# Second MLP product as one level of Strassen's scheme, its weight sums made on chip in the first block

### What is the reference?

```python
n1 = rmsnorm(h, g_mix); proj = n1 @ w_in                  # q, k, v, pool input u, gates
a = gqa_block_attention(q, k, v) @ w_attn_up              # 8 heads of 64, 2 kv heads, rotary
p = (pm * pool_scale) @ w_pool_up                         # means over 2, 4, 8, 16 tokens, less the token
h = h + (sig(g_a) * a + sig(g_p) * p) @ w_out
h = h + xo @ w_xo                                         # cross-attention into 256 memory tokens
n3 = rmsnorm(h, g_ffn)
h = h + jnp.square(jax.nn.relu(n3 @ w_ff1)) @ w_ff2       # 1024 -> 4096 -> 1024
return rmsnorm(h, g_final)
```

### What was edited?

With the contraction's 32 chunks in two halves, the 8 output chunks in two halves and the 512 tokens in two halves of 256, FF2 is a 2 x 2 product of blocks. For blocks 1 to 7 it is made in seven products instead of eight (`ff2_quick`): each pairs a sum, a difference or a quarter of the weights with one of the hidden activations H, with matmuls of 256 columns; VectorE adds the products into `h`. The five sums of weights for each of four output chunks (20 units) are made on VectorE in block 0 (`combine`), whose FF2 stays plain (BUILD = (0, 0)), and are stored in scratch. FF2's raw weights are cast in block 0 alone, and 8 of its 16 units are kept. H takes the norm's factor on VectorE in FF1, ahead of the square, instead of after FF2; sums and differences of H are made during FF1. `h` lies in wider tiles, pool sizes change, and the steps of attention and of the second sequence's first tiles get other places (SHARE, TILES).

```diff
+for _i in range(4):
+    for _m in (1, 3, 4, 6, 7):
+        SCRATCH[("FS", _i, _m)] = NSC
+        NSC += 1
...
-        aux.append((attention(*blocks[b]), (f"A{b - 1}", 0.6), (f"F{b - 1}", 0.97)))
+        steps, k = attention(*blocks[b]), 0
+        for n, lo, hi in SHARE:
+            part, k = steps[k:k + n], k + n
+            aux.append((part, (lo[0] + str(b - 1), lo[1]), (hi[0] + str(b - 1), hi[1])))
     for t, (a, b) in enumerate(TILES):
         aux.append((tile(t), a, b))
...
-TILES = ((("A1", 0.5), ("F1", 0.3)), (("F1", 0.3), ("F1", 0.9)), (("A2", 0.5), ("F2", 0.3)), (("F2", 0.3), ("F2", 0.9)))
+SHARE = ((6, ("A", 0.6), ("B", 0.0)), (6, ("B", 0.0), ("F", 0.0)), (6, ("F", 0.0), ("F", 0.53)), (16, ("F", 0.53), ("F", 0.97)))
+TILES = ((("F1", 0.0), ("F1", 0.45)), (("A2", 0.1), ("F2", 0.0)), (("F2", 0.0), ("F2", 0.45)), (("A3", 0.0), ("A3", 0.6)))
...
+PRE = False
...
-LATE.update({("G", i): 1 + i % 2 for i in range(8)})
-LATE.update({(name, i): i % 3 for i in range(16) for name in ("FA", "FB")})
+LATE.update({("G", i): i % 2 for i in range(8)})
+LATE.update({("FA", i): i % 3 for i in range(16)})
+LATE.update({("FB", i): BUILD[i % 4 // 2] for i in range(16)})
...
-        SIZES = dict(W=(10, 2048, BF16), M2=(10, 1024, F32), M1=(32, 512, F32), S1=(52, 512, BF16), KV=(4, 2048, BF16))
+        SIZES = dict(W=(10, 2048, BF16), M2=(14, 1024, F32), M1=(28, 512, F32), S1=(44, 512, BF16), KV=(4, 2048, BF16))
...
+            def hp(j):
+                return ap(c_["h"][j // 2])[:, j % 2 * 512:j % 2 * 512 + 512]
+
+            def hk(j):
+                return [(c_["h"][j // 2], j % 2 * 2 + t) for t in range(2)]
+
...
                            i == 7, [(c_["wb"][i // 2], i % 2), c_["P"][i]]) for i in range(8)], [b])
-                    D(lambda e: e.tensor_tensor(out=ap(h), in0=ap(b), in1=ap(h), op=ALU.add), 512, [b, h], [h])
-                    rounded(j, C_GFFN)
+                    D(lambda e: e.tensor_tensor(out=hp(j), in0=ap(b), in1=hp(j), op=ALU.add), 512, [b] + hk(j), hk(j))
+                    if not PRE:
+                        rounded(j, C_GFFN)
...
+            def hq(x, q, n=1):
+
+                return ap(x).bitcast(BF16)[:, q * 256:(q + n) * 256]
+
             def ff1_step(j):
+                i, hf = j % 16, j // 16
+
                 def f():
                     if j % 2 == 0:
                         c_["wf"] = weight("FA", j // 2)
@@ -1419,97 +1453,203 @@
                     b = V("f1", "D")
                     PE([mm(lambda: ap(b), wsl(w, (j % 2) * 1024 + kc * 128), lambda kc=kc: ap(n[kc]), kc == 0, kc == 7,
                            [(w, j % 2), n[kc]]) for kc in range(8)], [b])
+                    if i not in c_["H"]:
+                        c_["H"][i] = V("H", "M1")
+                    H = c_["H"][i]
+                    keys = [(H, 2 * hf), (H, 2 * hf + 1)]
                     rl = V("rl", "M1")
-                    A(lambda e: e.activation(out=ap(rl), in_=ap(b), func=AF.Relu), 512, True, [b], [rl])
-                    H = V("H", "S1")
-                    o = G.op((("dve", dve_t(512)), ("act", act_t(512, False))), None, [b, rl], [H])
-                    o.fn = lambda e, o=o: (e.tensor_tensor(out=ap(H), in0=ap(b), in1=ap(rl), op=ALU.mult) if o.eng == "dve" else
-                                           e.activation(out=ap(H), in_=ap(rl), func=AF.Square))
-                    c_["H"][j] = H
+                    if PRE:
+                        A(lambda e: e.activation(out=ap(rl), in_=ap(b), func=AF.Relu), 512, True, [b], [rl])
+                        o = G.op((("dve", dve_t(512)), ("act", act_t(512, False))), None, [b, rl], keys)
+                        o.fn = lambda e, o=o: (e.tensor_tensor(out=hq(H, 2 * hf, 2), in0=ap(b), in1=ap(rl), op=ALU.mult)
+                                               if o.eng == "dve" else
+                                               e.activation(out=hq(H, 2 * hf, 2), in_=ap(rl), func=AF.Square))
+                    else:
+                        r = c_["r"]
+                        D(lambda e: e.scalar_tensor_tensor(out=ap(rl), in0=ap(b), scalar=0.0, in1=ap(r), op0=ALU.max, op1=ALU.mult),
+                          512, [b, r], [rl])
+                        A(lambda e: e.activation(out=hq(H, 2 * hf, 2), in_=ap(rl), func=AF.Square), 512, False, [rl], keys)
+                    if hf == 1:
+                        sums(i)
+                        if not plain:
+                            differences(i)
                 return f
 
...
-            def ff2_step(j):
+            plain = [d for d in range(2) if blk <= BUILD[d]]
+            quick = [d for d in range(2) if blk > BUILD[d]]
+
+            def sums(i):
+
+                if not quick:
+                    return
+                H = c_["H"][i]
+                s1 = V("Hs", "S1")
+                c_.setdefault("Hs", {})[i] = s1
+                D(lambda e: e.tensor_tensor(out=ap(s1), in0=hq(H, 0, 2), in1=hq(H, 2, 2), op=ALU.add), 512,
+                  [(H, q) for q in range(4)], [(s1, 0), (s1, 1)], rate=2.0, port=True)
+                if i % 2 == 0:
+                    c_["s3t"] = V("Hd", "S1")
+                s3 = c_["s3t"]
+                c_.setdefault("Hd", {})[i] = (s3, i % 2)
+                D(lambda e: e.tensor_tensor(out=ap(s3)[:, i % 2 * 256:i % 2 * 256 + 256], in0=hq(H, 0), in1=hq(H, 3), op=ALU.add), 256,
+                  [(H, 0), (H, 3)], [(s3, i % 2)], rate=2.0, port=True)
+
+            def differences(i):
+
+                H = c_["H"][i]
+                quarters = lambda: ap(H).bitcast(BF16).rearrange("p (q c) -> p q c", c=256)
+                D(lambda e: e.tensor_tensor(out=quarters()[:, 1:3, :], in0=quarters()[:, 1:3, :], in1=quarters()[:, 0:4:3, :],
+                                            op=ALU.subtract), 512, [(H, q) for q in range(4)], [(H, 1), (H, 2)], rate=2.0, port=True)
+
+            def ff2_plain(jj, out):
+
                 def f():
-                    w = [weight("FB", j), weight("FB", 8 + j)]
-                    h, H, r = c_["h"][j], c_["H"], c_["r"]
+                    if out == 0:
+                        c_["fb"] = [weight("FB", k, keep=k < 4 or k >= 12) for k in (jj, 8 + jj, 4 + jj, 12 + jj)]
+                    w = c_["fb"][2 * out:2 * out + 2]
+                    j = jj + 4 * out
+                    H = c_["H"]
                     b = V("f2", "D")
-                    PE([mm(lambda: ap(b), wsl(w[k // 16], k % 16 * 128), lambda k=k: ap(H[k]), k == 0, k == 31,
-                           [wk(w[k // 16], k % 16 * 128), H[k]]) for k in range(32)], [b])
-                    t = V("f2r", "M1")
-                    D(lambda e: e.tensor_tensor(out=ap(t), in0=ap(b), in1=ap(r), op=ALU.mult), 512, [b, r], [t])
-                    TT(lambda e: e.tensor_tensor(out=ap(h), in0=ap(t), in1=ap(h), op=ALU.add), [t, h], [h])
-                    if j >= 1:
-                        stat_after(j - 1, "s4")
-                    if j == 7:
-                        stat_after(7, "s4")
-                        final()
+                    PE([mm(lambda: ap(b), wsl(w[k // 16], k % 16 * 128), lambda k=k: hq(H[k % 16], k // 16 * 2, 2), k == 0, k == 31,
+                           [wk(w[k // 16], k % 16 * 128)] + [(H[k % 16], k // 16 * 2 + q) for q in range(2)]) for k in range(32)], [b])
+                    D(lambda e: e.tensor_tensor(out=hp(j), in0=ap(b), in1=hp(j), op=ALU.add), 512, [b] + hk(j), hk(j))
+                    if out == 1 and blk == BUILD[jj // 2]:
+                        combine(jj)
                 return f
...
+            def combine(jj):
+
+                b11, b21, b12, b22 = c_["fb"]
+                for m, x, y, op in ((3, b12, b22, ALU.subtract), (4, b21, b11, ALU.subtract), (1, b11, b22, ALU.add),
+                                    (6, b11, b12, ALU.add), (7, b21, b22, ALU.add)):
+                    t = V("FS", "W")
+                    for hf in range(2):
+                        D(lambda e, t=t, x=x, y=y, op=op, hf=hf: e.tensor_tensor(
+                            out=ap(t)[:, hf * 1024:hf * 1024 + 1024], in0=ap(x)[:, hf * 1024:hf * 1024 + 1024],
+                            in1=ap(y)[:, hf * 1024:hf * 1024 + 1024], op=op), 1024, [(x, hf), (y, hf)], [(t, hf)], rate=2.0, port=True)
+                    store(wsc[SCRATCH[("FS", jj, m)]], lambda t=t: ap(t), 524288, [(t, 0), (t, 1)], [dram(("wsc", ("FS", jj, m)))])
+
+            def ff2_quick(d, m, bank):
 
                 def f():
-                    h, H, r = c_["h"][j], c_["H"], c_["r"]
-                    first = 0 if hf == 0 else 7
-                    if hf == 0:
-                        G.lw[(h, 1)], G.rd[(h, 1)] = list(G.lw[(h, 0)]), list(G.rd.get((h, 0), ()))
-                    kept = c_.setdefault("fb", {})
-                    w = kept.pop(j) if j in kept else [weight("FB", j), weight("FB", 8 + j)]
-                    if hf == 0 and j >= 4:
-                        kept[j] = w
-                    b = V("f2", "D")
```

(137 more changed lines are left out.)

85 lines of the change are left out of this document (28 added, 57 removed).

### Where does the old version spend its time?

The page is one execution under the profiler, slowest core; times in us unless marked ns, Lnnn a source line. Parts: engine busy times, 40 slices in busy tenths (PEclk is TensorE's granted clock), DMA queues, the critical chain, the costliest instruction groups (busy, mean ns, idle before and its releaser), DMA issues.

```text
span 2215.8 us, 34632 instructions; the slowest of 8 cores (2200.1 to 2215.8 us)
## 1 busy us (share of the span) xinstructions
PE 2160.2 (97%) x11331; PEld 949.3 (43%) x11331; DVE 1444.3 (65%) x1798; ACT 1488.6 (67%) x1904; POOL 393.1 (18%) x282
## 2 busy tenths in 40 slices
PE   9899999999999999999999999999999999999998
PEld 5443343334434444344434443444344443444457
DVE  5887787578776687756764588457854687556403
ACT  6888778558885577854787278845886478835551
POOL 1322421224131232111110121012110211010200
PEclk9999999999999999999999999999999999999999
DMA  9968968899495973935533462436433463336343
GB/s 278 310 192 267 315 230 281 272 299 311 139 334 182 332 253 124 305 137 196 182 113 116 160 219 93 145 120 212 158 120 124 154 217 115 123 133 219 129 170 130
DMA packets 143022, 438.27 MB, mean 198 GB/s; under 512 B 16000, under 2 KB 20224, under 8 KB 142848
## 3 DMA queue, kind: packets, MB, share of 16 engines
q1 hardware_dynamic: 142848, 436.06, 59.4%
HBM read 372.03 MB, written 63.96 MB: 197 GB/s over the span
## 4 chain that ended last, share of the span: by engine, by line
PE 83%; DMA 7%; ACT 4%; DVE 2%; issue 2%; SPq 1%; POOL 0%; DVEq 0%; ACTq 0%; POOLq 0%
PE ps L723 83%; DMA M_p<-wst 4%; DMA wsc<-W_p 2%; ACT M_p L1197 2%; SPq L731 1%; DVE M_p L836 1%; DMA outT<-M_p 1%; ACT W_p L743 1%; ACT M_p L1423 0%; DMA wsc<-M_p 0%; DVE W_p L746 0%; ACT M_p L831 0%; DVE M_p L1208 0%; DVE M_p L1497 0%; POOL W_p L746 0%
## 5 line engine op out<-in xcount | busy, mean ns | idle before, releaser
L723 PE MATMUL ps<-S_p,W_p 128*128 128x512 bf16 (+1 forms) x6400 | 1366.2, 369 | 9.1 <-DVE W_p L746 4.3
L723 PEld LDWEIGHTS ps<-S_p,W_p 128*128 128x128 bf16 x6400 | 611.0, 98 | 728.9 <-issue 86.4
L1197 ACT ACTIVATE M_p<-ps 128x2048 bf16<-128x2048 f32 x256 | 479.4, 1873 | 227.8 <-PE ps L723 221.3
L723 PE MATMUL ps<-M_p,W_p 128*128 128x512 bf16 (+1 forms) x1608 | 368.7, 378 | 6.6 <-ACT M_p L831 2.9
L1208 DVE TENSOR_TENSOR M_p<-M_p 128x1024 f32<-128x1024 f32 x216 | 271.4, 1257 | 155.3 <-ACT M_p L1197 152.7
L1209 DVE TENSOR_TENSOR M_p<-M_p 128x1024 f32<-128x1024 f32 x216 | 296.0, 1370 | 14.4
L819 POOL TENSOR_TENSOR M_p<-M_p 128x512 f32<-128x512 f32 x73 | 114.7, 1572 | 855.3 <-ACT M_p L810 850.0
L723 PEld LDWEIGHTS ps<-M_p,W_p 128*128 128x128 bf16 x1608 | 153.7, 98 | 202.1 <-issue 25.6
L810 ACT ACTIVATE M_p<-M_p 128x512 f32<-128x512 f32 x216 | 133.7, 624 | 101.2 <-DVE M_p L1404 51.6
L746 POOL CAST W_p<-M_p 128x1024 bf16<-128x1024 f32 x92 | 118.0, 1289 | 410.1 <-DMA M_p<-wst 186.1
L1423 ACT ACTIVATE M_p<-ps 128x512 f32<-128x512 f32 x256 | 151.2, 591 | 50.8 <-PE ps L723 48.9
(11 more groups left out here) (87 smaller groups left out, 1756.7 us busy)
## 6 DMA issues: line engine op xcount, KB each, us to landing
W_p<-wsc SPq DMA_DIRECT2D x391, 512.0 KB, 4.5
M_p<-wst SPq DMA_DIRECT2D x228, 512.0 KB, 9.3
wsc<-W_p SPq DMA_DIRECT2D x67, 512.0 KB, 8.8
M_p<-xT SPq DMA_DIRECT2D x120, 256.0 KB, 8.0
outT<-M_p SPq DMA_DIRECT2D x56, 256.0 KB, 5.8
n1d<-M_p SPq DMA_DIRECT2D x28, 256.0 KB, 6.8
M_p<-n1d SPq DMA_DIRECT2D x28, 256.0 KB, 7.3
pdd<-M_p SPq DMA_DIRECT2D x14, 256.0 KB, 4.4
```

The source lines that it names most:

```text
L723: return e.matmul(out(), lhsT=lhsT(), rhs=rhs(), start=start, stop=stop, skip_group_check=True, **kw)
L1197: A(lambda e: e.activation(out=b16(P).rearrange("p (a n) -> p a n", n=512), in_=ps[:, 0:4, :], func=AF.Exp, scale=0.125), 2048, True, S, [P])
```

### How fast was the old version?

| | before |
|---|---|
| time, median of 3 runs | 2221.86 us (2220.61 to 2226.3) |
| span of the profiled execution, slowest core | 2215.8 us (cores 2200.1 to 2215.8) |
| TensorE busy (matmul) | 2160.2 us, 97% |
| VectorE busy | 1444.3 us, 65% |
| ScalarE busy | 1488.6 us, 67% |
| GpSimd busy | 393.1 us, 18% |
| moved by DMA | 438.27 MB, mean 198 GB/s |

### What did the forecast say?

TensorE, busy 97% of the span, was taken to set the time. From 2221.9 us, less 46 for streaming, plus 7 for VectorE, plus 10 for block 0's waiting, less 2 for raw weights: 2191 us, range 2173 to 2216.

### Faster or slower?

Run time went down by 0.99%.

| | before | after |
|---|---|---|
| time, median of 4 runs | 2221.48 us | 2201.88 us |
| ratio to before | | 0.9901, 95% interval 0.9882 to 0.9919 |
| median span of the cores of each die | 2209.2, 2210.4 us | 2189.6, 2188.7 us |

The change is 20 us faster (1%); 31 us were forecast, in a range of 2173 to 2216 us.

A forecast was written before the change was run, and what follows sets the result against it.

The forecast's parts named there:

- The main cause: Second MLP product on TensorE: blocks 1 to 6 save 6.5 us each, the last 7.0, together 46 us.
- Block 0's transfers: Block 0, queues already full: storing 20 sums and two more units, 11 MB, brings 10 us of new waiting.
- VectorE, allowed 1 us a block: Norm multiply in the first MLP product, sums of H, 20 accumulations instead of 16 products: 7 us in all.
- Fewer raw weights, 2 us back: Weight casting: fewer raw weights are cast again later, so 2 us come back.
- The feared side: Narrow products' weights starve TensorE, 7 us in each of seven blocks, 35 in block 0: about 2230 us; slower 0.10.

### Why was the prediction right, and where it was off?

**The main cause, as forecast.** One product of eight is no longer streamed in seven blocks, and TensorE was the bound, so the kernel became faster. Worked out from the columns of all matmuls, TensorE's streaming fell from 2002.4 to 1953.1 us on one core, 49 us where 46 were forecast, since a matmul of 256 columns costs 109 ns, half of one of 512, although each needs its own weights. With all else of the change in place, and with attention and the second sequence's first tiles at the places that they had before it, seven products instead of eight in six blocks made the kernel 28 us faster, 2217.84 instead of 2245.67 us (23 to 33 by the two intervals), net of the additional weights and VectorE work that they bring; the last block, the seventh, ended 9 us shorter (121.6 to 112.6). The gain is no accident of the order: with another seed of the scheduler the ratio to before was 0.9908, against 0.9901.

**Why 20 us and not 31.** The time that TensorE does not stream grew by 24 us on that core (213.4 to 237.8), where the sum had allowed 15 net (10 for block 0, 7 for VectorE, 2 back).

- *Block 0's transfers, allowed 10 us.* Right place, right size: without making and storing the 20 sums the kernel took 2188.59 us, 12 us less, nearly all of it in block 0, whose stretch went from 262.4 to 249.9 us. That it is the transfers and not VectorE's additions is not shown, since the run left out both. And not 11 MB more were moved in that stretch, as forecast, but 3 (73.4 against 70.1), since it also reads fewer raw weights.
- *The start, allowed nothing.* This term was missing from the sum. The first product of block 0's MLP starts at 345.2 us instead of 334.4; 3.6 us of these 10.8 are streaming done earlier, 7.2 are lost. The prediction looked at the MLP alone, but the change also resizes the buffer pools and moves loads: 93.4 MB instead of 88.4 MB go through queues that are 84% busy in that stretch before the change. Storing the gates' weights later, leaving out the sums, or the old places left the start where it was (median of the cores 345 to 347 us), and the old seed brought it forward by 4 us of the 13 without moving the total; so what delays the start is not settled.
- *VectorE, allowed 1 us a block.* The term was too small, and the cause is not shown to be VectorE. From block 3 to block 6 the unstreamed time grew by 2.3 us a block (41.1 to 47.9 us in three), so a block became 4.7 us shorter where 6.9 us of streaming went. Most of it, 5.7 us in the three blocks, is fillers, matmuls that the program lays into idle time that it foresees; TensorE's waits for VectorE there sum to 1.7 us. VectorE does bind in places: in its fullest 30 us, busy 28.73, TensorE lost 1 us to it. But attention's old places, which leave more of VectorE beside the first product, made blocks 3 to 5 neither longer nor shorter (716.7 against 717.1 us). What the fillers cover is not shown.
- *Fewer raw weights, 2 us back.* Raw halves read fell from 228 to 182; none of the runs prices them by themselves.

**What the prediction did not see: the new places.** The change also moves the steps of attention and of the second sequence's first tiles to other places between the matmuls, and the sum gave that no term. With the old places the kernel took 2217.84 us, 16 us more, and most of the gain was gone; that is also just outside the range of 2173 to 2216 us. So the range was met in part by luck: an unseen gain of 16 us stood against unseen costs. By the runs, everything but the seven products of six blocks cost 22 us at the old places (2245.67 us), with the last block's 9 already gained; the seven products took off 28 and the new places 16. Of that cost making and storing the sums is 12 us and the start, by core, 7 or more; the remainder no run prices. The old places' loss lies in blocks 0 to 2 (818.8 against 799.4 us), into which the second sequence's first tiles are laid, and most of it is fillers; later blocks are equal. The two kinds of places were not put back singly, so that it is the tiles' is argued from where the loss lies. And the new places suit only the short groups: with plain groups of 7 us in blocks 1 to 6 the kernel took 2268.66 us, 23 us more than with plain groups and old places, at the same streamed time and with 20 us more of fillers. The timeline shows steps of attention running between the groups, one at a time, and those left over waiting for their exponentials behind the last group.

**The feared side.** Weights for the narrow products, at some 300 GB/s, did not starve TensorE: in the later blocks' second product it was busy 49.80 of 50 us at 224 GB/s. The recorded sum for this case does not come out: 7 us in each of seven blocks and 35 in block 0, less 46 saved and with 7 for VectorE, give 2267 us and not about 2230.

### What carries over to other kernels?

When a change takes work off the busiest engine, price the stages that the change passes through only once, such as making and storing prepared operands, and the start: 49 us were saved in seven blocks, and building the sums of weights alone took 12 back. Look at the length of an uninterruptible group of matmuls as well as at their total, because it sets how much other work can be laid between. And measure new places of work with and without the new computation: here the places were worth 16 us only together with the seven products, and cost 23 us without them.

### What did the runs show of the hardware that was not expected?

One wait of TensorE cost more than itself. Timeline on core 4 after, in block 0, and the granted clock by stretch (the third number from the end; 1.00 is 2.4 GHz, and the lower level, 1.2 GHz, would be 0.50):

```profile
358.58 1.90 PE L739 MATMUL ps<-S_p,W_p 128*128 128x512 bf16 x8
363.80 1.03 PE L739 MATMUL ps<-S_p,KV_p 64*128 64x512 bf16 x4 [3.32 <-ACT M_p L1213]
364.77 6.55 PE L739 MATMUL ps<-S_p,W_p 128*128 128x512 bf16 x24
371.25 0.60 PE L739 MATMUL ps<-S_p,KV_p 64*128 64x512 bf16 x4
```

```profile
350.00:364.00 14.00, 10.68 (x60) 4.01 (x60) 12.92 (x12) 10.08 (x10) 6.37 (x5) 0.99 1.01 308
364.00:371.00 7.00, 7.00 (x28) 2.56 (x24) 2.00 (x3) 5.61 (x7) 2.03 (x2) 0.77 0.98 365
```

TensorE idled for 3.32 us, and then part of the next 7 us was granted at 1.2 GHz (mean 0.77): 24 matmuls took 6.48 us, 270 ns each instead of 216, 1.3 us more on top of the wait. The records of the granted clock show 8.3 us at 1.2 GHz between the first products of blocks 0 and 1 on this core, and 0.2 to 12.2 us on the eight cores, where before the change there was none on any. At half the rate 8.3 us are about 4 us of the time that block 0 gave back (an estimate).

VectorE's sums of the hidden activations cost less than its additions of a product to `h` of the same width. Groups of VectorE on core 4 after (busy, mean ns | idle before):

```profile
L1568 DVE TENSOR_TENSOR M_p<-ps,M_p 128x512 f32<-128x512 f32 x112 | 77.0, 688 | 53.6 <-PE ps L739 51.6
L1501 DVE TENSOR_TENSOR M_p<-M_p 128x512 bf16<-128x512 bf16 x112 | 47.7, 426 | 2.9
L1488 DVE TENSOR_TENSOR S_p<-M_p 128x512 bf16<-128x512 bf16 x112 | 47.3, 422 | 11.4 <-ACT M_p L1471 11.4
```

422 to 426 ns for 512 columns in bf16 from on-chip memory, 688 ns for 512 in float32 with one operand from the accumulators. The Trainium skill ("VectorE: DVE Perf Modes", The perf-mode tier table) gives such two-operand operations twice the rate in bf16 and the plain rate with any accumulator operand; the rows agree in kind, at 1.6 times for this size; they do not tell the type from the place of the operand.
